# S5 output gate of a hybrid decoder: the matmul reads its moving operand in token order, the tanh evacuation writes densely

### What does this kernel compute?

```python
sy, s5r_new, s5i_new = _s5(s_u.astype(f32), s5_re, s5_im, ...)
sy = jax.nn.gelu(sy)                                   # 256 channels
sy = sy * jax.nn.sigmoid(jnp.einsum('btc,ce->bte', sy, s5_w_glu.astype(f32)))
s5_out = sy * jax.nn.silu(s_g.astype(f32))
...
mix = jnp.concatenate([ret_out, ml_out, s5_out, xa_out], axis=-1).astype(x.dtype)
y = x + jnp.einsum('bte,ed->btd', mix, w_out)
```

### What was edited?

The matmul of the output gate now reads `y1` as (j, s), s innermost, which is token order, and so fills its PSUM bank in token order. The moving operand of each matmul had 8 runs of 64 adjacent elements; it now has 64 groups of 8 elements that lie 256 elements (512 bytes) apart. ScalarE's evacuation, which read the bank densely by (s, j) and wrote `GT` 8 elements (32 bytes) apart, now reads and writes densely. VectorE's operations and the buffers are as before.

```diff
             key = ("gl", l, b, fo)
             ps = take(key, "A")
             for fi in range(2):
-                ins = e.matmul(ps[:, :].rearrange("p (s j) -> p s j", s=8), lhsT=wglu[:, fi, cc(fo)],
-                               rhs=y1(l, fi).rearrange("p (s j) -> p s j", s=8)[:, :, b * 64:(b + 1) * 64], start=(fi == 0), stop=(fi == 1))
+                ins = e.matmul(ps[:, :].rearrange("p (j s) -> p j s", s=8), lhsT=wglu[:, fi, cc(fo)],
+                               rhs=y1(l, fi).rearrange("p (s j) -> p j s", s=8)[:, b * 64:(b + 1) * 64, :], start=(fi == 0), stop=(fi == 1))
             ins.then_inc(*R.filled(key))
...
             key = ("gl", l, b, fo)
-            evac(key, GT[fo].rearrange("p (j s) -> p s j", s=8), bk(key)[:, :].rearrange("p (s j) -> p s j", s=8), AF.Tanh, scale=0.5)
+            evac(key, GT[fo], bk(key)[:, :], AF.Tanh, scale=0.5)
```

### What does the profiler show before the change?

How to read it: one execution, slowest core, us unless ns; L and a number is a source line. 1 busy time by engine, 2 the same in 40 slices (tenths; PEclk the granted TensorE clock), 3 DMA queues, 4 the chain that set the end, 5 groups by cost and what they waited for, 6 DMA issues and landing times.

```text
span 1078.1 us, 19463 instructions; the slowest of 8 cores (1062.9 to 1078.1 us)
## 1 busy us (share of the span) xinstructions
PE 830.4 (77%) x6900; PEld 405.1 (38%) x6900; DVE 669.1 (62%) x1362; ACT 465.6 (43%) x736; POOL 116.5 (11%) x165
## 2 busy tenths in 40 slices
PE   1476876768887879878999785887787968976994
PEld 0133533344444434223445442444443443322441
DVE  1264578857798763534583577875878765434375
ACT  2341342442644565654225233443454645755232
POOL 0000000006330000201000000004421010100000
PEclk9889988987998769989999896897899868987997
DMA  9975174200001439948988363310001056954164
GB/s 209 233 144 134 60 156 40 40 4 8 1 2 21 81 97 76 244 132 192 258 221 198 112 96 97 35 32 9 1 1 20 2 131 90 219 152 144 72 235 158
DMA packets 85822, 112.09 MB, mean 104 GB/s; under 512 B 10144, under 2 KB 55392, under 8 KB 84704
## 3 DMA queue, kind: packets, MB, share of 16 engines
q1 hardware_dynamic: 55472, 72.67, 24.1%
q0 software_dynamic: 30256, 38.18, 21.4%
HBM read 105.32 MB, written 26.91 MB: 123 GB/s over the span
## 4 chain that ended last, share of the span: by engine, by line
PE 53%; DVE 15%; issue 10%; ACT 10%; DMA 7%; SPq 3%; DVEq 1%; ACTq 0%; POOLq 0%
PE ps L701 25%; PE ps L1079 10%; PE ps L707 3%; DVE s_F L1569 3%; DMA s_F<-ck 3%; DVE s_wch L1569 3%; SPq L2309 3%; PE ps L729 2%; DMA s_F<-xT 2%; ACT L1243 2%; PE ps L922 1%; DMA s_F<-cv 1%; PE ps L827 1%; PE ps L884 1%; DVE s_F L1577 1%
## 5 line engine op out<-in xcount | busy, mean ns | idle before, releaser
L701 PE MATMUL ps<-s_hnT,s_wch 128*128 128x512 bf16 x1536 | 395.7, 414 | 30.7 <-ACT s_qb L1248 15.0
L701 PEld LDWEIGHTS ps<-s_hnT,s_wch 128*128 128x128 bf16 x1536 | 152.2, 104 | 238.8 <-issue 102.6
L1243 ACT ACT_TABLE_LOAD x83 | 106.5, 1283 | 2.6 <-PEq L348 1.1
L1079 PE MATMUL ps<-s_mix,s_wch 128*128 128x512 bf16 x384 | 96.4, 383 | 3.2 <-DVE s_mixs L1569 3.2
L1569 DVE TENSOR_TENSOR s_F<-ps,s_F 128x512 f32<-128x512 f32 x80 | 51.2, 685 | 63.5 <-ACT s_F L1471 28.5
L707 PE MATMUL ps<-s_wch,s_hnT 128*128 128x260 bf16 (+1 forms) x512 | 68.0, 286 | 14.0 <-DVE s_F L1569 7.4
L707 PEld LDWEIGHTS ps<-s_wch,s_hnT 128*128 128x128 bf16 x512 | 49.7, 102 | 26.7 <-issue 16.8
L1569 DVE TENSOR_TENSOR s_ET<-ps,s_kf 128x512 bf16<-128x512 f32 x64 | 41.1, 684 | 24.2 <-PE ps L827 22.9
L1079 PEld LDWEIGHTS ps<-s_mix,s_wch 128*128 128x128 bf16 x384 | 37.4, 99 | 48.3 <-issue 5.3
L1248 ACT ACTIVATE s_kT<-ps 128x1024 bf16<-128x1024 bf16 (+1 forms) x22 | 19.8, 901 | 69.9 <-PE ps L836 52.6
L2206 POOL DMA_DIRECT2D s_wch<-w_in x14 | 12.5, 895 | 314.5 <-PE ps L827 138.8
(11 more groups left out here) (325 smaller groups left out, 1320.6 us busy)
## 6 DMA issues: line engine op xcount, KB each, us to landing
s_wch<-w_in POOLq DMA_DIRECT2D x12, 1024.0 KB, 12.1
s_F<-c_rope SPq DMA_DIRECT2D x8, 1024.0 KB, 7.6
s_hnT<-xT SPq DMA_DIRECT2D x2, 2048.0 KB, 14.1
s_xb<-xT SPq DMA_DIRECT2D x2, 2048.0 KB, 29.6
s_F<-xT SPq DMA_DIRECT2D x2, 2048.0 KB, 19.3
s_mix<-xT SPq DMA_DIRECT2D x2, 2048.0 KB, 13.6
s_mix<-ck POOLq DMA_DIRECT2D x8, 512.0 KB, 4.8
s_F<-ck POOLq DMA_DIRECT2D x8, 512.0 KB, 16.7
```

The lines of the kernel that those rows point to most:

```text
L701: ins = e.matmul(ps[:, :], lhsT=wb[:, kt, c0:c0 + 128], rhs=hnT[:, kt, ts(b)], start=(kt == 0), stop=(kt == 7))
L1079: ins = e.matmul(ps[:, :], lhsT=wo[:, kt, cc(dt_ % 4)], rhs=mixt(kt, b), start=(kt == 0), stop=(kt == 7))
L1243: e.preload_act_table_set(home)
```

### How long did it take before?

| | before |
|---|---|
| measured time, median of 3 (lowest to highest) | 1079.89 us (1077.11 to 1079.89) |
| the profiled execution's own time / span of its slowest core | 1079.62 / 1078.1 us |
| TensorE busy | 830.4 us, 77% |
| VectorE busy | 669.1 us, 62% |
| ScalarE busy | 465.6 us, 43% |
| chain that ended last: TensorE / VectorE / ScalarE / DMA | 53% / 15% / 10% / 7% |

### What did the forecast say?

The prediction took TensorE as mostly the engine of the attention stage's chain, broken by waits for the sample cache. Strided matmuls added 3.6 us and evacuations saved 4, about 0, giving 1080.5 us, range 1074 to 1089.

### What happened to the run time?

Run time went up by 2.2%.

The change makes the kernel slower: against runs of the kernel before on the same chip the ratio is 1.0222, with a 95% interval of 1.0165 to 1.0279, about 24 us. The profiled execution took 1102.95 us, and its slowest core spans 1101.4 us.

The account below looks back on a forecast made before the run.

Parts of the forecast that it names:

- What a strided matmul costs: Output gate's matmuls: TensorE likeliest drops to half its rate on the strided read, adding 0.22 us to each matmul.
- How many lie on the path: Attention stage: only the 8 gate matmuls of blocks 2 and 3 per layer lie on the chain, 3.6 us over two layers.
- the sum: Both layers' attention stages: 3.6 us added by strided matmuls minus 4 us saved on evacuations, about 0.
- The evacuation's time: ScalarE's gate evacuation: 1106 ns with a scattered write, 600 ns dense, about 0.5 us off each of 16.
- The credit of 4 us: Shorter gate evacuations save 1 us in each of blocks 2 and 3, 2 us per layer, 4 us in all.
- The way named for the other side: Gate matmuls: 0.5 us on all 32, all on the chain, +16 - 4 = +12 us, 1092 us; slower by over 0.3%: 0.35.

### Why was the prediction wrong?

The main cause of the outcome is the strided read of the moving operand. TensorE takes 0.86 us per matmul with it and 0.22 us without, and with the read alone put back the kernel is at a ratio of 0.9986 (0.9937 to 1.0034) to the kernel before, where the change is at 1.0222. (There the gate's tokens come out in another order; but for the read, every engine's work is that of the changed kernel.) The loss has two parts. The first is the time for which TensorE is held: dense reads done four times, which hold it equally long in three of four blocks and longer in the last, lengthen the attention stages of both layers by 18.2 us over one dense read. The second is the clock: with strided reads the stages are a further 7.4 us longer, at a granted clock of 0.82 instead of 0.91. Over the whole kernel the dense repeats cost 11 us and not 18.2, as a stretch without gate matmuls was 8 us shorter with them for a reason that stays open; so the two sizes hold for the stages.

- **What a strided matmul costs. This step failed.** The prediction took half the dense rate as likeliest, +0.22 us for each matmul, and as a bound what ScalarE pays for a strided access, +0.5 us. The matmul gained 0.64 us. The slowdowns of ScalarE and VectorE are no measure of TensorE's: ScalarE had about 1.2 ns for each dense element to begin with (600 ns for 512), TensorE 0.43 ns (0.22 us for 512). What it costs was readable only from a strided matmul, and the rows that were used have none.
- **How many lie on the path. This step failed too.** Blocks 0 and 1 of layer 0 were counted as hidden behind the wait for the cache, and 16 of 32 matmuls as paid. Block 0 was never hidden: GpSimd issues the transfer only when TensorE has done the scores (L1038, from 436.05 us) that free its buffer (issue at 437.21), and these stand behind block 0's gate (432.11 to 433.65). What delays the gate delays the transfer, and both pairs of block 0 (0.43 and 0.54 us) are on the chain of the kernel before. Only block 1 runs beside the transfer, and there TensorE's own idle time was 3.2 us, not the chain's 16.28. Its four matmuls hold the engine for 2.6 us more than before, and the two transfers landed sooner (median 11.4 us behind their issue, before 16.7), so that wait is gone after. The later wait for `cv` shrank from 4.6 to 3.3 us. All blocks stand on the chain of the changed kernel. In block 2 the prediction counted four matmuls as on the chain, where the chain before has two.
- **The clock was not in the sum at all.** Behind the strided matmuls of blocks 0 and 1 in layer 0 the granted clock fell from 1.00 to between 0.64 and 0.66 for some microseconds, and the eight projections behind block 0 took 2.84 us instead of 1.83. With the dense reads done four times in the same place it stayed at 1.00.
- **The evacuation's time was right, its worth was not shown.** It fell from 1106 to 597 ns, as said. The credit of 4 us for it isn't seen: with dense reads and dense evacuations the kernel gained 0.14%, 1.5 us, within an interval that holds zero as well as 4 us.
- **The way named for the other side**, 0.5 us on each of 32 matmuls with all of them on the chain, was the right one, and too small: 12 us after the credit, where the ratio gives 24. With 0.64 us for each it would have had 20 us before the credit, less what the transfer waits take up, plus the clock.

### What carries over to other kernels?

Moving a stride from an evacuation into a matmul's operand trades about 0.5 us of ScalarE for 0.64 us on each of the two matmuls that fill a bank, and TensorE was the engine on the path. Look first for which engine holds the chain, and then put the reordering on the one that has slack; if it must be TensorE, the bank side was cheaper here (0.43 us against 0.86). And set against a long wait in the chain the idle time of the engine that waits: only that much can hide added work, not the transfer's whole length. Work that stands ahead of what lets the transfer be issued is not hidden at all.

### What did the runs show of the hardware that was not expected?

In the changed kernel the strided matmul's time hardly depends on the clock. The first pair of block 1 in layer 0 takes 0.86 us each, at a granted clock of 1.00 (455 to 459 us on the slowest core), and the four of block 3 take 3.54 / 4 = 0.885 us, at 0.54 (503 to 510). Dense matmuls of the gate take 0.22 us each at the first level, and took 1.82 / 4 = 0.46 us in block 3 of the kernel before. So the lower clock added next to nothing to the strided matmuls themselves; it was paid by the dense ones behind them. And TensorE had no pause from the first strided matmul of block 0 to the end of its second pair (4.1 us, with scores between the pairs), and yet did not keep its clock in layer 0 on any core, where with dense reads of the same length it did on all eight. In layer 1 it kept it on two cores of eight. Matmuls made slow on the other side, by writing their PSUM bank 32 bytes apart (0.43 us each), left the clock of the stages at 0.92.
